# Two input chunks of a decoder layer started group by group of weights

**Profiler page.** How to read it: one execution, slowest core, us unless ns; L and a number is a source line. 1 busy time by engine, 2 the same in 40 slices (tenths; PEclk the granted TensorE clock), 3 DMA queues, 4 the chain that set the end, 5 groups by cost and what they waited for, 6 DMA issues and landing times.

```text
span 1753.4 us, 29784 instructions; the slowest of 8 cores (1746.3 to 1753.4 us)
## 1 busy us (share of the span) xinstructions
PE 1651.4 (94%) x9280; PEld 799.3 (46%) x9280; DVE 911.2 (52%) x1767; ACT 976.0 (56%) x1466; POOL 360.2 (21%) x457
## 2 busy tenths in 40 slices
PE   3899999999889999999999999979999999999998
PEld 1455555555544444445445433433444444444343
DVE  2677877777756566648447522882112112121276
ACT  3545545445568898898888899762121111121254
POOL 2456555564460000000000100001020010100222
PEclk8999999999989999999999999999999999999999
DMA  9744444443120000000000393569220110202754
GB/s 272 213 109 121 121 121 122 120 115 105 27 37 1 1 1 1 1 1 1 1 1 1 49 163 67 182 245 177 58 96 1 48 73 1 91 30 61 180 168 145
DMA packets 39798, 145.85 MB, mean 83 GB/s; under 512 B 4192, under 2 KB 4576, under 8 KB 36448
## 3 DMA queue, kind: packets, MB, share of 16 engines
q1 hardware_dynamic: 28800, 102.99, 17.3%
q0 software_dynamic: 10848, 40.97, 13.9%
HBM read 156.59 MB, written 28.31 MB: 105 GB/s over the span
## 4 chain that ended last, share of the span: by engine, by line
PE 70%; DVE 10%; ACT 8%; issue 6%; DMA 3%; POOL 2%; SPq 0%; DVEq 0%; ACTq 0%; POOLq 0%
PE ps L284 14%; PE ps L1046 9%; PE ps L1409 9%; PE ps L1384 9%; PE ps L1386 9%; ACT arena L1076 6%; PE ps L1033 5%; PE ps L1031 5%; PE ps L1422 3%; DVE arena L600 2%; DMA arena<-w_in 1%; PE ps L968 1%; PE ps L972 1%; POOL arena L770 1%; PE ps L977 1%
## 5 line engine op out<-in xcount | busy, mean ns | idle before, releaser
L1076 ACT ACTIVATE arena<-ps 128x1024 bf16<-128x1024 f32 (+1 forms) x576 | 533.1, 974 | 71.1 <-PE ps L1031 39.1
L284 PE MATMUL ps<-arena 128*128 128x512 bf16 (+2 forms) x1920 | 387.2, 354 | 35.8 <-ACT arena L426 29.9
L1046 PE MATMUL ps<-arena 128*128 128x512 bf16 (+3 forms) x1280 | 332.6, 349 | 13.5 <-DVE arena L1161 13.3
L284 PEld LDWEIGHTS ps<-arena 128*128 128x128 bf16 x1920 | 181.6, 98 | 193.8 <-issue 47.8
L1471 ACT ACTIVATE arena<-ps 128x512 f32<-128x512 f32 x88 | 52.5, 597 | 244.4 <-PE ps L1386 244.3
L1555 DVE TENSOR_TENSOR arena<-arena,ps 128x512 bf16<-128x512 f32 x88 | 60.5, 688 | 239.6 <-ACT arena L1471 239.3
L1046 PEld LDWEIGHTS ps<-arena 128*128 128x128 bf16 x1280 | 117.1, 97 | 140.8 <-issue 34.9
L1031 PE MATMUL ps<-arena 96*128 96x512 bf16 (+3 forms) x640 | 167.7, 352 | 9.9 <-ACT arena L1076 4.5
L1384 PE MATMUL ps<-arena 128*128 128x512 bf16 x704 | 170.7, 384 | 4.1 <-DVE arena L1555 4.1
L1033 PE MATMUL ps<-arena 128*128 128x512 bf16 (+3 forms) x640 | 164.0, 345 | 7.0 <-ACT arena L1076 4.9
L1386 PE MATMUL ps<-arena 128*128 128x512 bf16 x704 | 168.7, 380 | 0.0
(11 more groups left out here) (201 smaller groups left out, 2130.1 us busy)
## 6 DMA issues: line engine op xcount, KB each, us to landing
arena<-x_all SPq DMA_DIRECT2D x80, 512.0 KB, 3.4
arena<-xt_all POOLq DMA_DIRECT2D x16, 1024.0 KB, 9.6
hs<-arena SPq DMA_DIRECT2D x32, 512.0 KB, 3.2
arena<-hs SPq DMA_DIRECT2D x32, 512.0 KB, 4.4
arena<-w_in SPq DMA_DIRECT2D x8, 1024.0 KB, 15.7
out<-arena SPq DMA_DIRECT2D x16, 512.0 KB, 2.9
arena<-w_gate POOLq DMA_DIRECT2D x8, 704.0 KB, 24.6
arena<-w_up POOLq DMA_DIRECT2D x8, 704.0 KB, 30.3
```

Of the source, the lines that this page charges most:

```text
L284: ins = e.matmul(pbank(c, pos)[:, 0:ncol], lhsT=XT[c % 2][:, kc, slot * 128:(slot + 1) * 128], rhs=w_in3[:, kc, c0:c0 + ncol], start=(kc = ...
L1046: ins = e.matmul(ACC[run(t) % 2][:, 512 - w:512], lhsT=VV[:, blk, 64 * a:64 * a + 128], rhs=pr[:, j, :], start=(first(t) and j == 0), stop ...
L1076: e.activation(out=prob_view(t), in_=score_view(t), func=AF.Exp).then_inc(a_ex, 1)
```

**Timings so far.**

| what | before |
| --- | --- |
| time, median of 3 runs | 1754.8 us |
| time of the profiled execution | 1755.02 us |
| its span, slowest core (core 1) | 1753.4 us |
| spans of the 8 cores | 1746.3 to 1753.4 us |
| mean granted TensorE clock of the cores | 0.981 to 0.987 |
| PE busy | 1651.4 us (94%) |
| ACT busy | 976.0 us (56%) |
| DVE busy | 911.2 us (52%) |
| POOL busy | 360.2 us (21%) |
| PE's share of the chain that ended last | 70% |
| PE idle before the projection's matmuls (L284) | 35.8 us, 29.9 of them until ACT at L426 |

**Task.**

```python
def token_mixer(xn, positions, w_in, ...):
    proj = xn @ w_in                      # 1024 -> 2720 columns
    # rq, rk, rv, rg: 512 columns each; cq 384; ckv 256; kr 32
    rq = rope(rq.reshape(shp), positions)
    rk = rope(rk.reshape(shp), positions) * (RET_HEAD_DIM ** -0.5)
    ry = retention_chunkwise(rq, rk, rv.reshape(shp))
    ret_out = jax.nn.silu(rg) * head_groupnorm(ry, ret_gn_w)
    ...
```

**Change tried.** The first two chunks get an order of their own on every engine; chunks 2 to 15 keep theirs. Chunk 0 makes its four keys, then its four values, then its four latents and the query latent, so that only one group of weights after the other is needed. Chunk 1 makes keys, values and latents, and the queries and gates of both chunks come after them. The order of the groups in memory puts the query latents' group fourth. The own block of chunk 0 gets its own places for transposed x, keys and values. There are six places for weights in transit instead of five, two of them elsewhere, and the first x tiles are loaded behind the second group of weights.

```diff
-W_GROUPS = [(512, 512), (1024, 512), (2432, 288), (0, 512), (1536, 512), (2048, 384)]
+W_GROUPS = [(512, 512), (1024, 512), (2432, 288), (2048, 384), (0, 512), (1536, 512)]
...
+    KH3_0 = A.bf(512)
+    VA3_0 = A.bf(512)
...
-    WST = [wstage[:, i * 2048:(i + 1) * 2048] for i in range(4)] + [cqnT.bitcast(F32)[:, 0:2048]]
+    rstage = retT.bitcast(F32)
+    WST = ([rstage[:, 0:2048], rstage[:, 2048:4096]] + [wstage[:, o:o + 2048] for o in (512, 4608)]
+           + [wstage[:, o:o + 1152] for o in (2560, 6656)])
+    w_buf = (0, 1, 2, 3, 4, 5, 0, 1, 2, 3, 0, 1)
+    XT3_0 = at_bf(m_carry + 8192 + 512, 1024).rearrange("p (k t) -> p k t", k=8)
+    w_use = [w_buf[:j + 1].count(w_buf[j]) for j in range(12)]
...
+    KEYS, VALS, LATS = (0, 3, 6, 9), (1, 4, 7, 10), (2, 5, 8, 11)
+    outs = [(0, p) for p in KEYS + VALS + LATS + (14,)]
+    outs += [(1, p) for p in KEYS + VALS[:2] + LATS + VALS[2:]] + [(0, 12), (0, 13), (1, 12), (1, 13), (1, 14)]
+    outs += [(c, p) for c in range(2, NCH) for p in range(15)]
+    out_no = {cp: i for i, cp in enumerate(outs)}
+    turn_of = {cp: i for i, cp in enumerate([(c, p // 3) for c, p in outs if p % 3 == 0])}
+
     def pbank(c, pos):
-        return banks[(15 * c + pos) % 4]
+        return banks[out_no[c, pos] % 4]
+
+    def turned_x(c, s):
+        return XT3_0 if (c, s) == (0, 3) else XT[c % 2][:, :, s * 128:(s + 1) * 128]
+
+    def keys_of(c, s):
+        return KH3_0 if (c, s) == (0, 3) else KH[s]
+
+    def vals_of(c, s):
+        return VA3_0 if (c, s) == (0, 3) else VA[s]
 
     def xs_tile(n):
-        return XS0[n] if n < 4 else XS[(n - 4) % 2]
+        return XS0[n] if n < 4 else (XS0[n - 4] if n in (6, 7) else XS[n % 2])
+
...
-            if j == 2:
+            if j == 4:
                 for n in range(4):
                     e.dma_start(out=XS0[n], in_=x_all[n * 128:(n + 1) * 128, :]).then_inc(d_x0[n], 16)
-            if j == 11:
+            if j == 8:
                 for n in range(4, 6):
-                    e.dma_start(out=XS[n - 4], in_=x_all[n * 128:(n + 1) * 128, :]).then_inc(d_x[n - 4], 16)
-            if j >= 5:
-                e.wait_ge(a_w, 2 * (j - 4))
-                e.wait_ge(v_w, 2 * (j - 4))
+                    e.dma_start(out=XS[n % 2], in_=x_all[n * 128:(n + 1) * 128, :]).then_inc(d_x[n % 2], 16)
+                for n in range(6, 8):
+                    e.wait_ge(a_st, n - 3)
+                    e.dma_start(out=XS0[n - 4], in_=x_all[n * 128:(n + 1) * 128, :]).then_inc(d_x0[n - 4], 16)
+            if j >= 6:
+                was = w_buf[:j][::-1].index(w_buf[j]) + 1
+                e.wait_ge(a_w, 2 * (j - was + 1))
+                e.wait_ge(v_w, 2 * (j - was + 1))
             m = 4 * WG[g][1]
-            e.dma_start(out=WST[j % 5][:, 0:m], in_=w_in[:, w_off[g] + half * m:w_off[g] + (half + 1) * m]).then_inc(d_w0[j % 5], 16)
-        for n in range(6, NBLK):
-            e.wait_ge(a_st, n - 1)
-            e.dma_start(out=XS[(n - 4) % 2], in_=x_all[n * 128:(n + 1) * 128, :]).then_inc(d_x[(n - 4) % 2], 16)
+            e.dma_start(out=WST[w_buf[j]][:, 0:m], in_=w_in[:, w_off[g] + half * m:w_off[g] + (half + 1) * m]).then_inc(d_w0[w_buf[j]], 16)
+        for n in range(8, NBLK):
+            e.wait_ge(a_st, n - 3 if n < 10 else n - 1)
+            e.dma_start(out=XS[n % 2], in_=x_all[n * 128:(n + 1) * 128, :]).then_inc(d_x[n % 2], 16)
...
-            g = pos % 3 if pos < 12 else pos - 9
+            g = pos % 3 if pos < 12 else (4, 5, 3)[pos - 12]
             slot = pos // 3 if pos < 12 else 3
             if c == 0 and (pos < 3 or pos >= 12):
                 e.wait_ge(a_w, 4 * (g + 1))
                 e.wait_ge(v_w, 4 * (g + 1))
-            i = 15 * c + pos
+            i = out_no[c, pos]
...
-        for c in range(NCH):
+        e.wait_ge(d_xt[0], 16)
+        for pos in KEYS + VALS:
+            if pos == KEYS[3]:
+                e.wait_ge(d_xt3, 16)
+            output(0, pos)
+        for s in range(4):
+            output(0, LATS[s])
+            states(0, s)
+        output(0, 14)
+        e.wait_ge(d_xt[1], 16)
+        for pos in KEYS + VALS[:2] + LATS[:2]:
+            output(1, pos)
+        turn_ck(0)
+        output(1, LATS[2])
+        output(1, LATS[3])
+        turn_kc(0)
+        states(1, 0)
+        output(1, VALS[2])
+        states(1, 1)
+        output(1, VALS[3])
+        states(1, 2)
+        output(0, 12)
+        output(0, 13)
+        states(1, 3)
+        turn_qk(0)
+        output(1, 12)
+        scores(0)
+        output(1, 13)
+        output(1, 14)
+        outputs_y(0)
+        for c in range(2, NCH):
             e.wait_ge(d_xt[c % 2], 16 * (c // 2 + 1))
             for pos in range(15):
                 output(c, pos)
+                if c == 2 and pos == 0:
+                    turn_ret(0)
                 if pos in (4, 7, 10, 13):
                     states(c, (pos - 4) // 3)
-                if c >= 1:
-                    if pos == 1:
-                        turn_qk(c - 1)
-                    elif pos == 3:
-                        scores(c - 1)
-                    elif pos == 4:
-                        turn_ck(c - 1)
-                    elif pos == 5:
-                        outputs_y(c - 1)
-                    elif pos == 7:
-                        turn_kc(c - 1)
-                    elif pos == 11:
-                        turn_ret(c - 1)
+                if pos == 1:
+                    turn_qk(c - 1)
+                elif pos == 3:
+                    scores(c - 1)
+                elif pos == 4:
+                    turn_ck(c - 1)
+                elif pos == 5:
+                    outputs_y(c - 1)
+                elif pos == 7:
+                    turn_kc(c - 1)
+                elif pos == 11:
+                    turn_ret(c - 1)
...
         ca.e = e
+        trig(0)
         convert(0)
+        convert(1)
         for n in range(4):
             stat(n)
-        trig(0)
-        for g in range(1, 3):
-            convert(g)
-        for c in range(NCH):
+        convert(2)
+        for s in range(3):
+            latent(0, s)
+        convert(3)
+        latent(0, 3)
+        trig(1)
+        latent(0, 4)
+        for n in range(4, 8):
+            stat(n)
+        latent(1, 0)
+        latent(1, 1)
+        put_ck(0)
+        latent(1, 2)
+        latent(1, 3)
+        put_kc(0)
+        convert(4)
+        convert(5)
+        gate(0)
+        put_qk(0)
+        stat(8)
+        stat(9)
+        latent(1, 4)
+        trig(2)
+        stat(10)
+        gate(1)
+        put_ret(0)
+        stat(11)
+        for c in range(2, NCH):
...
         def state_before(c):
             e.wait_ge(p_u, 4 * c + 3)
+            if c >= 1:
+                e.wait_ge(p_y, c)
...
         e.wait_ge(v_const, 2)
         convert(0)
+        turn_products(0, 0)
+        turn_products(0, 1)
+        convert(1)
+        turn_products(0, 2)
+        turn_products(0, 3)
         token_scales(0)
-        for g in range(1, 3):
-            convert(g)
-        for c in range(NCH):
+        values(0, 0)
+        convert(2)
+        for s in range(1, 4):
+            values(0, s)
+        convert(3)
+        state_before(0)
+        state_after(0)
+        latent_arg(0)
+        turn_products(1, 0)
+        latent_norm(0)
+        turn_products(1, 1)
+        key_rope(0)
+        turn_products(1, 2)
+        turn_products(1, 3)
+        token_scales(1)
+        values(1, 0)
+        values(1, 1)
+        convert(4)
+        values(1, 2)
+        values(1, 3)
+        convert(5)
+        turn_products(0, 4)
+        turn_products(1, 4)
+        probabilities(0)
+        state_after(1)
+        group_stats(0)
+        state_before(1)
+        group_out(0)
+        token_scales(2)
+        for c in range(2, NCH):
...
-        e.dma_start(out=XT[0], in_=xt_all[0]).then_inc(d_xt[0], 16)
+        e.dma_start(out=XT[0][:, :, 0:384], in_=xt_all[0, :, :, 0:384]).then_inc(d_xt[0], 16)
+        e.dma_start(out=XT3_0, in_=xt_all[0, :, :, 384:512]).then_inc(d_xt3, 16)
...
         angles(0)
+        angles(1)
+        for i in range(4):
+            turned(0, i)
+        e.wait_ge(d_w0[4], 16)
+        e.dma_start(out=XT[1], in_=xt_all[1]).then_inc(d_xt[1], 16)
         row_root(0)
-        angles(1)
-        for c in range(NCH):
+
+        def carried(c):
+            e.wait_ge(v_R, c)
+            e.tensor_tensor(out=Tt, in0=Rst, in1=gam, op=ALU.mult).then_inc(g_T, 1)
+
+        turned(1, 0)
+        latent_root(0)
+        carried(1)
+        for i in range(1, 4):
+            turned(1, i)
+        row_root(1)
+        angles(2)
+        e.wait_ge(p_o, out_no[0, 11] + 1)
+        e.dma_start(out=XT[0], in_=xt_all[2]).then_inc(d_xt[0], 16)
+        turned(0, 4)
+        turned(1, 4)
+        group_root(0)
+        angles(3)
+        row_root(2)
+        for c in range(2, NCH):
+            e.wait_ge(p_o, 15 * c)
             if c + 1 == NCH:
...
-            if c == 0:
-                e.wait_ge(d_w0[4], 32)
```

(141 more changed lines are left out.)

**Predicted.** It took waits for data in the first two chunks as the limit. The third chunk starting at 89.5 instead of 94.7 us gave 5 us, the half-speed stretch perhaps 2 or 3 more: 1747 us, range 1737 to 1757.

**After the run.** Slower: a run takes 0.88% more time than it did.

| what | before | after |
| --- | --- | --- |
| time, median | 1755.18 us | 1769.89 us |
| ratio to before | 1 | 1.0088, 95% interval 1.0076 to 1.0099 |
| spans of the 8 cores | 1746.3 to 1753.4 us | 1763.4 to 1768.0 us |
| mean granted TensorE clock of the cores | 0.981 to 0.987 | 0.984 to 0.988 |
| PE busy | 1651.4 us | 1648.2 us |

A forecast was written before the change was run, and what follows sets the result against it.

The forecast's parts named there:

- The first wait stays: Before TensorE's first output: the 21.49 us wait was to remain, since that output needs the same weights and x.
- the sum: Third chunk's start after the change: 21.5 us, about 60 us of work, then 2, 2 and 4 us idle, making 89.5 us.
- The second wait shrinks: Before TensorE's second output: three more keys, about 1.8 us each, fill the 8.46 us wait; x no longer precedes the second group.
- The third chunk starts at about 94.7 us before: Third chunk's start in the old kernel, taken as 91.53 us plus 896 of 1408 columns of 4.92 us.
- The lead of 5 us: At the third chunk's start: 89.5 us after the change against about 94.7 us before, thus 5 us less.
- the 60 us of work: TensorE's work before the third chunk's start: 94.7 us without idle times of 21.49, 8.46, 2.11 and about 3 us.
- Bubbles of 2, 2 and 4 us: TensorE idle time added after the change: values' start, second chunk's x, and the end of the first two chunks.
- the end of the pair: End of the first two chunks: some 4 us, as the first chunk's scores, statistics and gates follow serially with little else for TensorE.
- The half-speed stretch: Early stretch at granted TensorE clock 0.58: a little of it may come back, 2 or 3 us.
- A change here reaches the end: Stage 2 and 3 follow unchanged, so a gain in the first two chunks shows in the kernel's time.
- The way to the other side: Fixed ScalarE and VectorE orders hold back transfers, first chunk's serial tail outweighs the wait: third chunk near 100 us, time 1760 us.

**Why the prediction was wrong.**

It said 1747 us, between 1737 and 1757; the kernel took 1769.89 us instead of 1755.18.

**The main cause.** The first chunk's transposed x, one load before, became two loads cut by tokens, three blocks and the own block. That turned 144 packets of 7.3 KB into 2,080 of 505 bytes. They ran beside weights in packets of 4.5 KB, and landed 29.2 and 46.8 us after their issue instead of 14.0 us. TensorE started at 31.1 us instead of 20.7 us (core 0) and after three outputs waited 10.4 us more. With the load whole again and the rest of the change kept (and a copy of 1.04 us on GpSimd added), the kernel took 1752.16 us: the load accounts for 17.7 us. It was the run length and not the number of transfers, since two loads cut by channels, with long runs, gave 1753.98 us; and it was the company, since the short packets landed in 10.7 us while all weights were held back. Their own time on the transfer engines was 10.3 to 10.5 us of all 16 both ways.

The Trainium skill, in "DMA: Bandwidth & Descriptors", section "Queues, rings and completion order", says that each transfer engine takes turns between its queues, a whole packet at a time. The trace agrees with turns by packet: 2,080 against 2,698 packets in 50 us while the bytes were 1.05 against 12.09 MB. The page has 9 to 17 descriptors in a typical packet, while the profile's count here, 2,048 plus 32, is that of single runs. So the trace does not show how many runs went in one turn; with as many on either queue, the shares would come out the same. The same page's section "Why small descriptors are slow (HBM only)" has a fixed overhead of about three cycles for each packet, 27% on 256 bytes. The trace agrees that short runs cost by themselves, and by more: alone they moved 100 GB/s on full engines (1.05 MB in 10.5 us), against 350 GB/s from 20 to 30 us in the kernel before.

**The step that failed** is "The first wait stays: the first output needs the same weights and x". It does need the same bytes, but I took the load of x as unchanged although the diff cut it in two and shortened each run. The wait went from about 21 to 31 us, and a second one of 10.4 us came that the sum did not have.

**The second wait shrinks, x no longer ahead of the second group of weights.** True once the load is whole: four keys ran from 21.03 us and the values started after a wait of 0.80 us, where the kernel before idled 8.46 us. In the changed kernel this gain was hidden behind the wait for x.

**The third chunk starts at about 94.7 us before.** A misread: in the row of 24 matmuls at 91.53 us of the kernel before (core 1) the query latents come first, and the third chunk's first two outputs follow. It starts at 92.9 us on that core (91.53 + 4.92 x 384/1408) and at 91.3 us on core 0. The lead of 5 us does not hang on it, as the misread start is also in the 60 us of work: with 92.9 us the work is about 58 us and the start after about 87.5 us.

**Bubbles of 2, 2 and 4 us.** With the whole load the third chunk started at 87.73 us on core 0, as that sum gives. TensorE idled 10.1 us between its first output and that start, in nine waits of 0.5 to 2.0 us, against 8 in my sum and 13.6 us before. But the price of the end of the pair, which I had put ahead of that start at 4 us, falls behind it and is larger. TensorE waited 4.00 us within the third chunk for the first chunk's gated result, which the new order wants after one output, and ran the next output at a lower granted clock (0.83 from 90 to 100 us). From the start of the third chunk to the transposes of the second chunk's rotary keys, where the regular beat is back, the new order took 22.2 us and the old one 15.2. So a lead of 7.2 us at the start, by the medians of the cores, was gone by then: 107.7 against 107.6 us. The order itself was worth 0.14% (0.9986, interval 0.9975 to 0.9997), or 2.9 us by the medians, where I had 8. That the wait and the clock took the lead back is read from the rows and not tested by a run.

**The half-speed stretch comes back in part.** It came back: from 30 to 40 us the granted clock was 0.58 to 0.60 on five of the eight cores before (1.00 on the other three), and 1.00 on all eight with the whole load. But from 90 to 100 us, after the wait of 4 us, it was 0.66 to 0.83 on all eight, where the kernel before had 1.00.

**A change here reaches the end.** Between the changed kernel and the one with the whole load it does: 18.0 us at those transposes, 17.7 us in the time. Against the kernel before, both new kernels did about 3 us better at the end than at that place (14.7 instead of 18.1 us late, and 2.9 us ahead instead of level). In the profiled executions the cores' mean granted clock was 0.987 to 0.990 with the whole load and 0.981 to 0.987 before; what raised it no run shows.

**The way to the other side** was named as conversions and transfers held back by the fixed orders, and a serial end of the first chunk that costs more than the wait it replaces, with 1760 us. The sign was that of the result, and the serial end did take back the lead, but the loss came from the split load, which was not named.

**What to carry to other kernels.**

Before a load is split, count its runs: a cut across the contiguous dimension multiplies the packets, and beside a queue of long packets the load here got its share by packets and not by bytes. Cut along the outer dimension, or load whole and copy the piece on the chip: the copy here stood in GpSimd's idle time. And a late load costs by the order of its users; nearly the same landings cost 7.8 us where other work stood between the blocks (the old order with the split load alone, 1762.82 us) and 17.7 us where they were wanted one straight after the other.

**What the runs showed of the hardware.**

- 2,080 packets of about 505 bytes on the software queue took 10.7 us alone and 46.8 us beside packets of 4.5 KB on the hardware queue: 4.4 times, with the same bytes. A load of the same size in packets of 7.3 KB took 14.0 to 14.7 us in the same company.
- The same short packets took 10.5 us of all 16 transfer engines alone and 10.3 us in company, 100 GB/s for themselves; what the company added was waiting, not engine time.
- Busy transfer engines moved less with the short packets among the long ones: a share of 1.05 with 276 GB/s from 20 to 30 us, where before a share of 1.01 moved 350 GB/s.
